# Summing the gated expert rows of a token: six rows or all eight on TensorE

## The chip, the cores and the metric

The kernel runs on one core of one Trainium2 chip. The metric is the device time of one execution in microseconds (us); lower is better. The time before is the median of three runs.

## What is computed

Two layers of a transformer-like trunk are computed for 512 tokens of width 1024, in float32: a Mamba-2 mixer in layer 0, forgetting attention in layer 1, and behind each a mixture of experts (MoE) with 64 experts, of which each token uses eight, and one shared expert. Cut to the part that the change touches:

```python
# per layer; t: (512, 1024) tokens
_, eidx = lax.top_k(jnp.where(emask, sel, -jnp.inf), TOP_K)          # TOP_K = 8 experts of a token
wsel = jnp.take_along_axis(scores, eidx, axis=1)
wsel = wsel / jnp.sum(wsel, axis=-1, keepdims=True) * ROUTED_SCALE   # its eight gates
out = (silu(t @ ws1) * (t @ ws3)) @ ws2                              # shared expert
out = out + sum over the eight chosen experts e of gate[t, e] * expert_e(t)
x = layer_norm(DN_ALPHA * x + (1 + gate2) * out, ln2_g, ln2_b)
```

## The kernel before

Tokens stand in four tiles of 128 (`t` = 0 to 3), one token to a partition. In the expert loop every expert's 128-row result is scattered by an indirect transfer into a DRAM tensor, `expert_rows` (`part_dram`), so that the eight results of a token lie side by side: row `8 * token + k`. When all are written, the **combine** follows, once in each layer. It is written out by hand; every engine has its own instruction stream and they meet at semaphores.

- **The sync engine (SP)** loads the eight rows of each token back, a tile at a time in two halves of four rows each, 2048 KB a half (L2230). There are two buffers, `part[0]` and `part[1]`, for four tiles. From tile 2 on the load of the first half waits until TensorE has read the first half of tile t - 2 (`part_read`), and that of the second half until TensorE has finished tile t - 2 (`("parts", l, t - 2, 1)`) and VectorE has passed its own reads of that tile (`dve_step`, L2228). Behind the last of these loads in SP's order stand, in layer 0, the router weights and the key/value weights of the attention (L2239, L2242), and in layer 1 the output (L2250).
- **ScalarE** makes, for each tile and each row number k below `PE_ROWS`, a 128x128 diagonal matrix of that row's gates from the identity (L1207), in `gdiag`, and counts up `gdiag_ready` after each tile. It then waits to take the square roots of the layer norm.
- **TensorE** multiplies each diagonal with the rows of that number and adds them up in PSUM: per tile two banks of 512 columns, first half of the rows first (L822). It runs through the tiles in order and waits, for each half, for its transfer only; before a tile also for `gdiag_ready` and for its two PSUM banks, used two tiles earlier.
- **VectorE** adds the rows from `PE_ROWS` on by itself: per row one multiply-and-add over 128x1024 from SBUF into `SH`, which holds the shared expert's and the residual's part (L1782). Then it adds both PSUM banks to `SH` (L1789), takes the statistics of the layer norm, and normalises and scales the tile (L1502 to L1517).
- **GpSimd** adds the norm's bias (L1961) and counts up `x_ready`. In layer 0 TensorE's next work, transposes of the new `X` (L471), waits for that; in layer 1 the output does.

The three loops over the row number:

```python
# TensorE, per tile t and half h
for k in range(PART_HALF * h, min(PART_HALF * (h + 1), PE_ROWS)):
    mm = pe.matmul(psum[:, banks[n], :], gdiag[:, PE_ROWS * t + k, :],
                   part[t % 2][:, k, 512 * n:512 * n + 512],
                   start=(k == 0), stop=(k == PE_ROWS - 1))
# ScalarE, per tile t
for k in range(PE_ROWS):
    ins = act.activation(gdiag[:, PE_ROWS * t + k, :], ident[:, :], ACT.Copy, scale=gk[:, t, k:k + 1])
# VectorE, per tile t, ahead of the two adds from PSUM
until_part(dve, l, t, 1)
for i in range(PE_ROWS, TOPK):
    step(dve.scalar_tensor_tensor(SH[:, t, :], part[t % 2][:, i, :], gk[:, t, i:i + 1], SH[:, t, :], ALU.mult, ALU.add))
    settle()
```

Of the kernel before, what the change touches and what calls it, by code (L numbers as in the profile page):

```python
# [63 lines left out]
RING = 3  # L64
SLOTS = 8
YROWS = 4
PE_ROWS = 6
NOWHERE = 2 * S * TOPK


def trunk(nc, x, c, ada_w, ada_b, ln1_g, ln1_b, ln2_g, ln2_b, ssm_w_in, ssm_conv_w, ssm_conv_b,
# [4 lines left out]
    with ctx:  # L76
# [10 lines left out]
        def view(kb, *dims):  # L87
            n = 1
            for d in dims:
                n *= d  # L90
            v = arena[:, int(kb * KB):int(kb * KB) + n]
            names = "abcd"[:len(dims)]
            if len(dims) == 1:
                return v
            return v.rearrange(f"p ({' '.join(names)}) -> p {' '.join(names)}",
                               **dict(zip(names[1:], dims[1:])))
# [52 lines left out]
        part = [view(95, TOPK, D), view(16, TOPK, D)]  # L149
        gdiag = view(127, T * PE_ROWS, P)  # L150
        lnrow_moe = [view(80, D), view(84, D)]
# [273 lines left out]
        def _(pe):  # L425
# [218 lines left out]
            def experts(l):  # L644
# [168 lines left out]
                for t in range(T):  # L813
# [4 lines left out]
                    for h in range(2):  # L818
                        until_part(pe, l, t, h)
                        for n in range(2):  # L820
# [4 lines that stand above are left out]
                            if h:  # L825
# [151 lines left out]
        def _(act):  # L977
# [172 lines left out]
            def experts(l):  # L1150
# [54 lines left out]
                for t in range(T):  # L1205
                    for k in range(PE_ROWS):
                        ins = act.activation(gdiag[:, PE_ROWS * t + k, :], ident[:, :], ACT.Copy, scale=gk[:, t, k:k + 1])  # L1207
                    ins.then_inc(gdiag_ready, 1)
# [1072 lines left out]
```

## Time and profile before

| | us |
|---|---|
| median of three runs (2188.43 to 2189.36) | 2188.58 |
| the profiled execution's own time | 2188.76 |
| its span, first to last instruction | 2186.9 |
| TensorE busy in it | 1942.8 (89%) |
| VectorE busy | 970.4 (44%) |
| ScalarE busy | 514.0 (24%) |
| GpSimd busy | 638.3 (29%) |

The mean granted TensorE clock of that execution is 0.948 of full speed. Times in the rows are microseconds from the start of the span. The combine of layer 0 lies at about 1168 to 1227, that of layer 1 at about 2125 to 2187, the end. A float32 matmul call over 512 columns stands in the trace as two weight loads and two matmul records; 4 tiles of 12 calls are 96 records a layer. The ends of matmuls are modelled, the starts of weight loads are not said to be.

### The profile page before, as it was taken

To read this page: it belongs to the slowest core of one execution; us is meant where nothing else is said; L and a number is where in the kernel's file an instruction comes from. 1 tells how busy PE (TensorE), PEld (TensorE's weight loads), DVE (VectorE), ACT (ScalarE), POOL (GpSimd) and SP (SyncE) were. 2 spreads that over 40 slices of the span, in tenths; PEclk is the share of its full clock that TensorE was granted. 3 is DMA by queue.
4 is the path that set the end of the run, shared out by engine and by line. 5 is a ranking of instruction groups with operands and counts; after the bars stand their busy time and mean duration, and the time that the engine had idled before them with its cause. 6 is when DMAs were issued, how large, how long until landed. Compare 5 with 4: busy or idle time off the path is not lost.

```text
span 2186.9 us, 28808 instructions
## 1 busy us (share of the span) xinstructions
PE 1942.8 (89%) x10092; PEld 1320.9 (60%) x10092; DVE 970.4 (44%) x2205; ACT 514.0 (24%) x1159; POOL 638.3 (29%) x854
## 2 busy tenths in 40 slices
PE   2899999888978789999997899989967799998978
PEld 2544444775435678887774544477545688887753
DVE  4677744675044752222234501067364922222336
ACT  3333310653002112221111101066212122221220
POOL 3333300362013364443331200011041454443422
PEclk9899999999996899999998799999977999999999
DMA  9566465100127489999997522100064699999977
GB/s 336 209 237 231 154 231 192 39 1 1 58 61 237 123 257 308 298 294 298 300 307 300 193 77 77 39 1 1 20 194 132 183 291 300 304 309 312 309 239 321
DMA packets 389508, 424.92 MB, mean 194 GB/s; under 512 B 33572, under 2 KB 300068, under 8 KB 387364
## 3 DMA queue, kind: packets, MB, share of 16 engines
q1 hardware_dynamic: 351396, 352.28, 49.6%
q0 software_dynamic: 38016, 71.39, 9.0%
q8 instruction: 57, 0.93, 0.2%
q14 instruction: 39, 0.32, 0.0%
HBM read 417.26 MB, written 73.40 MB: 224 GB/s over the span
## 4 chain that ended last, share of the span: by engine, by line
PE 48%; SPq 26%; DVE 10%; issue 5%; POOL 4%; DMA 3%; ACT 2%; POOLq 0%; DVEq 0%; ACTq 0%
SPq L2189 15%; SPq L2186 10%; PE psum L638 5%; PE psum L543 5%; PE psum L529 5%; PE psum L729 4%; PE psum L822 4%; DVE arena L1617 3%; PE psum L853 3%; PE psum L967 3%; PE psum L890 3%; PE psum L873 3%; DVE arena L1313 2%; PE psum L741 2%; PE psum L668 1%
## 5 line engine op out<-in xcount | busy, mean ns | idle before, releaser
L729 PE MATMUL psum<-arena 128*128 128x128 f32 x4096 | 486.6, 277 | 25.8 <-DMA arena<-in_moe_w_dram 24.6
L729 PEld LDWEIGHTS psum<-arena 128*128 128x128 f32 x4096 | 471.9, 193 | 33.9 <-issue 26.3
L1169 ACT ACTIVATE arena<-psum 128x512 f32<-128x512 f32 x256 | 139.4, 594 | 505.9 <-PE psum L715 487.3
L741 PE MATMUL psum<-arena 128*128 128x512 f32 x512 | 242.0, 595 | 0.2
L1689 DVE TENSOR_TENSOR arena<-arena,psum 128x128 f32<-128x128 f32 x128 | 36.7, 286 | 458.9 <-PE psum L729 458.9
L1700 DVE TENSOR_TENSOR arena<-psum,arena 128x512 f32<-128x512 f32 x256 | 176.0, 691 | 76.2 <-PE psum L741 74.0
L1999 POOL TENSOR_TENSOR passed<-ones 128x1 f32<-128x1 f32 x256 | 50.3, 197 | 464.9 <-DVE arena L1700 454.0
L529 PE MATMUL psum<-arena 128*128 128x512 f32 x384 | 175.6, 619 | 0.0
L715 PEld LDWEIGHTS psum<-ident,arena 128*128 128x128 f32 x1024 | 122.2, 143 | 77.2 <-issue 64.4
L1313 DVE SCALAR_TENSOR_TENSOR arena<-arena,condT 128x512 f32<-128x512 f32 x126 | 150.7, 1196 | 11.9 <-DMA arena<-in_ada_w_dram 7.5
L715 PE MATMUL psum<-ident,arena 128*128 128x128 f32 x1024 | 136.5, 278 | 11.8 <-DMA arena<-h_rows,idx 11.8
L2014 POOL DMA_INDIRECT arena<-h_rows,idx x128 | 134.9, 1054 | 22.7 <-issue 7.1
L2023 POOL DMA_INDIRECT expert_rows<-arena,idx x128 | 129.8, 1014 | 29.7 <-issue 28.7
L1961 POOL TENSOR_TENSOR arena<-arena 128x1024 f32<-128x1024 f32 x16 | 45.2, 2823 | 303.4 <-DVE arena L1517 303.4
L529 PEld LDWEIGHTS psum<-arena 128*128 128x128 f32 x384 | 75.9, 200 | 92.7 <-issue 92.7
L741 PEld LDWEIGHTS psum<-arena 128*128 128x128 f32 x512 | 87.4, 191 | 63.0 <-issue 62.0
L1617 DVE TENSOR_SCALAR arena<-slot_no,arena 128x128 bf16<-128x128 bf16 x512 | 115.1, 306 | 23.0 <-PE psum L694 22.9
L1922 POOL TENSOR_TENSOR arena<-arena 128x2048 f32<-128x2048 f32 (+1 forms) x20 | 73.1, 3657 | 161.9 <-ACT arena L1025 161.1
L638 PE MATMUL psum<-arena 128*128 128x512 f32 x256 | 112.0, 600 | 4.8 <-issue 2.8
L980 ACT ACTIVATE arena<-psum 128x512 f32<-128x512 f32 x60 | 35.8, 597 | 331.1 <-PE psum L543 103.3
L543 PE MATMUL psum<-arena 128*128 128x512 f32 x256 | 111.8, 594 | 0.0
L822 PE MATMUL psum<-arena 128*128 128x512 f32 x192 | 88.0, 621 | 24.9 <-DMA arena<-expert_rows 24.9
(244 smaller groups left out, 2391.3 us busy)
## 6 DMA issues: line engine op xcount, KB each, us to landing
arena<-in_moe_w_dram SPq DMA_DIRECT2D x384, 512.0 KB
arena<-in_ada_w_dram SPq DMA_DIRECT2D x32, 1024.0 KB, 5.3
arena<-expert_rows SPq DMA_DIRECT2D x16, 2048.0 KB, 13.9
arena<-in_ssm_w_in_dram SPq DMA_DIRECT2D x10, 2048.0 KB, 10.3
arena<-in_ada_w_dram SPq DMA_DIRECT2D x8, 2048.0 KB, 11.4
arena<-in_ssm_w_out_dram SPq DMA_DIRECT2D x4, 2048.0 KB, 9.2
arena<-in_kv_w_dram SPq DMA_DIRECT2D x4, 2048.0 KB, 16.5
arena<-in_kv_ada_w_dram SPq DMA_DIRECT2D x4, 1024.0 KB, 5.6
```

The costliest lines, as they stand in the source:

```text
L529: mm = pe.matmul(ps[:, :], w[:, k, P * j:P * j + P], HT[:, k, :], start=(k == 0), stop=(k == KC - 1))
L543: mm = pe.matmul(ps[:, :], HT[:, k, P * t:P * t + P], w[:, k, :], start=(k == 0), stop=(k == KC - 1))
L638: mm = pe.matmul(ps[:, :], xbcT[:, k, tok(t)], w[:, k % KC, :], start=(k == 0), stop=(k == XT - 1))
L715: mm = pe.transpose(psum[:, b, P * j:P * j + P], xg[u % 4][:, P * k:P * k + P], ident[:, :])
L729: mm = pe.matmul(psum[:, b, 0:P], w[:, k, :], xeT[u % 2][:, k, :], start=(k == 0), stop=(k == KC - 1))
L741: mm = pe.matmul(psum[:, b, :], aT[u % 2], exp_w[u][:, 2, 512 * n:512 * n + 512], start=True, stop=True)
L822: mm = pe.matmul(psum[:, banks[n], :], gdiag[:, PE_ROWS * t + k, :], part[t % 2][:, k, 512 * n:512 * n + 512], start=(k == 0), stop=(k == ...
L1313: ins = dve.scalar_tensor_tensor(ada_acc[0], ada_dve[:, k, :], condT[:, k:k + 1], ada_acc[0], ALU.mult, ALU.add)
L1617: ins = dve.tensor_scalar(onehot[e % 4][:, t, :], slot_no[:, :], pos[:, t, e:e + 1], None, ALU.is_equal)
L1700: dve.tensor_tensor(yrow[u % YROWS][:, cols_], psum[:, b, :], g2bc[:, cols_], ALU.mult).then_inc(drained[b], 1)
L2186: sp_.dma_start(exp_w[u][:, n, :].rearrange("p (k f) -> p k f", k=KC), src.rearrange("o (k p) f -> p (o k) f", p=P)).then_inc(exp_in[u], 16)
L2189: sp_.dma_start(exp_w[u][:, 2, :], src.rearrange("o f d -> f (o d)")).then_inc(exp_in[u], 16)
```

## The change

One constant is raised:

```diff
@@ -64,7 +64,7 @@
 RING = 3
 SLOTS = 8
 YROWS = 4
-PE_ROWS = 6
+PE_ROWS = 8
 NOWHERE = 2 * S * TOPK
```

Through it, in each tile: TensorE's second half has four row numbers in place of two for each of its two PSUM banks, so that a tile has 16 matmul calls in place of 12; ScalarE makes 8 diagonals in place of 6; VectorE's loop over rows is empty, and only its wait for the second half's transfer and the two adds from PSUM are left. `gdiag` grows from 12 to 16 KB a partition, into a place that the expert weights of slot 3, already under its old end, and the layer norm's gate row of the mixer hold at other times. SP's wait for VectorE's reads (L2228) is passed by an older count.

## Rows read from the trace of the kernel before

**Rows 1.** Chain of waits, 1150 to 1320: start, us, what.
```profile
1168.37 7.25 DMA arena<-expert_rows
...
1175.75 44.27 PE psum L822 x96
...
1220.05 0.70 DVE arena L1789
...
1227.58 1.98 PE psum L471 x8
...
1231.20 13.81 PE psum L842 x64
1245.01 57.32 PE psum L853 x128
```

**Rows 2.** Weight loads of L822 in 1181.5 to 1219.2, grouped: busy, mean ns | idle.
```profile
L822 PEld LDWEIGHTS psum<-arena 128*128 128x128 f32 x88 | 16.6, 190 | 21.2 <-issue 21.2
```

**Rows 3.** Busy time of each engine by stretch, layer 0; clock, DMA share, GB/s last.
```profile
1175.70:1181.50 5.80, 5.75 (x7) 2.49 (x8) 0.86 (x1) 0.00 (x0) 0.00 (x0) 0.52 0.96 405
...
1188.40:1198.70 10.30, 10.30 (x25) 4.56 (x24) 9.09 (x11) 0.20 (x1) 3.31 (x1) 1.00 1.01 430
...
1209.00:1219.40 10.40, 10.40 (x25) 4.56 (x24) 9.68 (x12) 0.20 (x1) 3.32 (x1) 1.00 1.05 376
```

**Rows 4.** The same by stretch, layer 1.
```profile
2132.60:2137.00 4.40, 4.33 (x5) 1.85 (x6) 0.00 (x0) 0.00 (x0) 0.00 (x0) 0.51 0.95 406
...
2155.20:2165.50 10.30, 10.30 (x25) 4.56 (x24) 9.50 (x12) 0.20 (x1) 3.32 (x1) 1.00 1.01 431
```

**Rows 5.** Instructions in order of time, 1204 to 1228, VectorE and GpSimd.
```profile
1204.30 4.57 DVE L1782 SCALAR_TENSOR_TENSOR arena<-arena,gk 128x1024 f32<-128x1024 f32 x2
...
1214.71 4.56 DVE L1782 SCALAR_TENSOR_TENSOR arena<-arena,gk 128x1024 f32<-128x1024 f32 x2
...
1219.31 1.44 DVE L1789 TENSOR_TENSOR arena<-psum,arena 128x512 f32<-128x512 f32 x2
1220.83 1.29 DVE L1502 BATCH_NORM_STATS2 bn<-arena 128x6 f32<-128x512 f32 x2
...
1225.17 2.35 POOL L1961 TENSOR_TENSOR arena<-arena 128x1024 f32<-128x1024 f32 x1 [6.97 <-DVE arena L1517]
```

**Rows 6.** Weight loads in order of time, the last one of L822 in each layer.
```profile
1218.99 0.19 PEld L822 LDWEIGHTS psum<-arena 128*128 128x128 f32 x1 [0.24 <-issue]
...
2175.40 0.19 PEld L822 LDWEIGHTS psum<-arena 128*128 128x128 f32 x1 [0.24 <-issue]
```

**Rows 7.** VectorE at the end of the combine of layer 1, in order of time.
```profile
2175.71 1.44 DVE L1789 TENSOR_TENSOR arena<-psum,arena 128x512 f32<-128x512 f32 x2
```

**Rows 8.** Who waited for whom, 1165 to 1232: us in total, times, longest.
```profile
PE psum L822 <- DMA arena<-expert_rows: 12.3, 1, 12.3
DVE arena L1789 <- PE psum L822: 5.3, 3, 4.2
```

**Rows 9.** ScalarE in order of time, layer 0.
```profile
1160.95 7.11 ACT L1207 ACTIVATE arena<-ident,gk 128x128 f32<-128x128 f32 x24 [2.75 <-DVE gk L1676]
1168.08 1.28 ACT L1137 ACT_TABLE_LOAD   x1
1191.58 0.20 ACT L1137 ACTIVATE sd<-sd 128x1 f32<-128x1 f32 x1 [22.21 <-DVE sd L1507]
```

**Rows 10.** SP's issues in order of time, layer 0.
```profile
1185.60 0.32 SPq L2230 DMA_DIRECT2D arena<-expert_rows  x1
...
1200.18 16.60 SPq L2242 DMA_DIRECT2D arena<-in_kv_w_dram  x3
```

**Rows 11.** L2230 in 1185 to 1186, one issue: from issue to landing.
```profile
DMA to landing us min/median/max: 13.4/13.4/13.4
```

**Rows 12.** L2242, all three issues: from issue to landing.
```profile
DMA to landing us min/median/max: 15.1/17.8/20.2
```

## The prediction

> **What bounds the kernel now.** I began with the chain of waits around the combine of layer 0 [rows 1]. The reader is to see one piece of TensorE, L822, that lasts 44.27 us, starts when the first half tile has landed (1168.37 + 7.25 and a little) and ends where VectorE's last add from PSUM begins. After it the chain runs through the layer norm of the last tile, its bias, the transposes (L471) and straight back into TensorE: L842, then L853.
>
> One piece can still hide gaps, so next come the weight loads, whose starts are recorded, unlike the ends of matmuls. 88 of them stand in the part of L822 that runs at full clock, with 16.6 us busy and 21.2 us between them [rows 2]: (16.6 + 21.2) / 88 = 0.4295 us from one to the next. The idle part is put down to "issue", to no other engine. By stretch, a tile of 24 records takes 10.30 us, which is 24 times the same price, at a granted clock of 1.00, that is 2.4 GHz [rows 3]; in layer 1 likewise [rows 4].
>
> Those rows show why this place is hard to read: in the same 10.30 us VectorE is busy for 9.09 to 9.68 us, and the transfers run at a DMA share of about 1.0 with some 430 GB/s. Three resources lie within a tenth of each other. VectorE's order of time shows its part: the two multiply-and-adds of a tile take 4.57 us, and the next pair begins 10.4 us after the last [rows 5]. What decides among the three is who waits for whom [rows 8]: TensorE waited for a transfer once, for 12.3 us, ahead of the first tile, and for nothing else in L822; VectorE waited for TensorE in three adds. So TensorE's stream is unbroken, and the other two keep up with it, just.
>
> **The change part by part.** *TensorE, added.* Four more calls a tile, each two records: 8 records a tile, 32 a layer, 64 in both. At 0.4295 us this is 13.74 us a layer and **27.5 us** in all. From above: L853, with 128 such records in 57.32 us, its slow start included [rows 1], gives 0.448 us, so 28.7 us. From below there is no cheaper row of this form; a record can only become cheaper if something held it up, and the stream shows nothing that did. The new calls stand at the end of each tile, in a stream already at full clock, so I take 0.4295.
>
> One page speaks against this price. The Trainium skill, "TensorE: Matmul & The Clock Gate", section "Back-to-back issue gap", gives about 131 ns as sustained spacing of matmuls of 512 columns paired with weight loads. Taken for a record, the added work would be 64 x 0.131 = 8.4 us and a tile 4.2 us, far below VectorE's and the transfers' pace, so that the change could gain. The trace has 0.4295 us for a record here; the measurement decides.
>
> *VectorE, removed.* Two multiply-and-adds a tile. They would be worth something only behind the last matmul of the last tile, since before it TensorE sets the pace. There the pair starts at 1214.71 and takes 4.56 us, the two adds from PSUM start at 1219.31, so the second at about 1219.31 + 0.72 = 1220.03 [rows 5]. TensorE's last weight load started at 1218.99 [rows 6], and the chain has its last sum at 1220.02 [rows 1]: pair and matmuls arrived together. Without the pair the second add still waits for TensorE: nothing gained. From below: were the modelled end wrong and the sum there as soon as the last weights are in (1218.99 + 0.19 = 1219.18), the add could have come 0.85 us earlier, 1.7 us in both layers. Layer 1 has the same picture, adds at 2175.71 [rows 7] and last weight load at 2175.40 [rows 6]. I take 0 and keep 1.7 for the range. After the change VectorE needs 10.3 - 4.57 = 5.7 us of a tile of 13.7 and cannot be late.
>
> *ScalarE, added.* 24 diagonals take 7.11 us, 0.296 us each [rows 9]; 8 more take 2.4 us. They end at 1170.4 in place of 1168.1 and the table load behind them at 1171.8; TensorE starts at 1175.75, and the first square root is due at 1191.58. The first transfer hides them; with that cover gone they would cost at most 2.4 us a layer.
>
> *Transfers and SP.* TensorE's first half of a tile is as before, so the load for tile 2 is issued at 1185.60 as now [rows 10]; it took 13.4 us [rows 11], landing at 1199.0, when TensorE was just arriving (tile 2 begins at about 1198.7). Now TensorE comes 3.4 us later: transfers gain slack, and a few tenths of waiting may vanish, 0.3 us a layer at most. The last half waits for the end of tile 1, two longer tiles later: 2 x 3.43 = 6.9 us. Behind it in SP's queue are the key/value weights, so 1207.0 in place of 1200.18 [rows 10]; with the longest landing, 20.2 us [rows 12], the first is in at 1227. L853 wants it at 1245.01 now [rows 1] and at 1258.7 then. VectorE's own reads of `part` are gone, so L2228 never holds a load.
>
> *GpSimd and the rest.* The bias add of the last tile, 2.35 us, had no multiply-and-add beside it [rows 5] and stays. Banks, buffers and what follows stand as before, only later.
>
> *Clock.* Each layer's L822 starts at about half clock: the slow stretch is 5.8 us in layer 0 at 0.52 [rows 3] and 4.4 us in layer 1 at 0.51 [rows 4]. Its length differs by 1.4 us between two like places, worth 0.7 us; everything behind layer 0's combine is moved by 13.7 us, so such stretches may fall otherwise. For three of them I allow 2 us to either side.
>
> *Sum.* 2188.76 (the profiled execution's own time, 1.86 above its span) + 27.5 = 2216.3; that execution is 0.18 above the median, so 2188.58 + 27.5 = **2216.1 us**, 1.25% slower. Bounds: 27.5 - 1.7 - 0.6 - 2 = 23.2 gives 2211.8; 28.7 + 2 = 30.7 gives 2219.3.
>
> **The rivals.** *VectorE or the transfers set the pace, and TensorE is only in step with them* (faster). For it: VectorE has hardly a gap in those stretches, and a matmul's end is modelled. It decides if a record can go in under 10.3 / 32 = 0.32 us, so that 16 calls fit in today's tile. Then transfers would lead: two halves of 2048 KB at 430 GB/s are 4.88 us each, the last of eight landing at 1175.7 + 7 x 4.88 = 1209.9; its 16 records at 0.32 take 5.1 us, to 1215.0 in place of 1220.0. That is 5 us a layer, **2178 us**. The page cited above would have it so. Against it: no TensorE wait in L822, and weight loads at an even 0.43 us. Chance 0.03.
>
> *The added calls go into time in which TensorE waits for transfers anyway* (no change, **2188.6 us**). For it: a DMA share of 1.0 and a load for tile 2 that lands just in time. Against it: the one wait is ahead of the first tile [rows 8], and its 12.3 us cannot be filled by later tiles' work. Chance 0.03.
>
> *Only layer 1 pays, because layer 0's delay is taken up behind it* (13.7 us, **2202.3 us**). It needs L853 or later work to wait for a transfer with a start of its own. The key/value weights were in by about 1220, some 25 us before L853, and the chain is TensorE from 1231.20 on [rows 1]. Chance 0.03.
>
> *The longer stretch loses the full clock.* Were the 64 records at 1.2 GHz, 0.86 us each, they would cost 55 us: **2243.6 us**. The rows show 1.00 through the whole stretch once reached. Chance 0.02.
>
> **How the numbers follow.** The forecast gets the remaining 0.89. Range 2211 to 2220: the sum's bounds, rounded outward; it leaves out the rivals, 0.11, and a little of its own. A change of 0.2%, 4.4 us, is about what a measurement can tell from none: faster 0.03, same 0.03, slower 0.94.
>
> **What would show it.** In the changed profile: 128 records of L822 a layer, weight loads still 0.43 us apart, the piece in the chain near 44.3 + 13.7 = 58.0 us; L1782 gone; VectorE idle before every L1789 with TensorE as releaser; one wait of TensorE for a transfer in L822, as now; the start of L842, counted from the start of L822, 13.7 us later (55.45 now). The prediction is wrong if the spacing falls below 0.4 us, if TensorE waits for a second transfer, or if the distance from L842 to layer 1's L822 changes by more than the clock's 2 us.

## The result and the profile after

The changed kernel took 2216.74 us in the median of four runs (2204.51 to 2221.51), the kernel before 2188.51: a ratio of 1.0133, 95% interval 1.0079 to 1.0187. Run again beside the kernel before it came out at 1.0111 (1.0083 to 1.0139). It is slower: 28.2 us by the medians of the first runs and 21.5 by those of the repeat (29.1 and 24.3 by the means), where 27.5 us or 1.25% were forecast.

The chain of waits around the combine of layer 0, changed kernel (start, us, what):

```profile
1172.22 57.66 PE psum L822 x128
...
1229.90 0.70 DVE arena L1789
...
1241.05 13.80 PE psum L842 x64
```

It is the piece of [rows 1] with 128 records for 96, 57.66 us long for 44.27, and still no gap before VectorE's last add. The weight loads of its part at full clock, grouped (busy, mean ns | idle):

```profile
L822 PEld LDWEIGHTS psum<-arena 128*128 128x128 f32 x118 | 22.4, 190 | 28.2 <-issue 28.2
```

(22.4 + 28.2) / 118 = 0.4288 us a record, against 0.4295 in [rows 2]. Who waited for whom in layer 0's combine:

```profile
DVE arena L1789 <- PE psum L822: 51.8, 8, 25.2
...
PE psum L822 <- DMA arena<-expert_rows: 12.7, 1, 12.7
```

TensorE waits once for a transfer, as in [rows 8] (in layer 1 once too, 12.4 us); VectorE waits for TensorE in all eight adds where it waited in three. Busy time by stretch, one tile in each line:

```profile
1188.70:1202.40 13.70, 13.70 (x33) 6.05 (x32) 5.24 (x9) 0.20 (x1) 2.34 (x1) 1.00 1.00 429
1202.40:1216.10 13.70, 13.70 (x33) 6.05 (x33) 5.24 (x9) 0.20 (x1) 2.35 (x1) 1.00 1.02 368
1216.10:1229.80 13.70, 13.70 (x34) 6.00 (x33) 5.24 (x9) 0.20 (x1) 2.35 (x1) 1.00 0.81 297
```

Beside [rows 3] a tile takes 13.70 us for 10.30, VectorE is busy for 5.24 us of it for 9.09 to 9.68, and the transfers fall from a DMA share of 1.0 to 0.81 by the last tile: two of the three resources that were level have got slack, and the third pays.

This execution was the quickest of its four, though, with a span only 15.8 us over that of before. Split at the starts of L822 and L842, its difference is -3.5 us up to layer 0's combine, +13.4 in it, -8.2 from there to layer 1's combine and +14.2 from that to the end. The two combines account for 27.6 us; the other two terms had to be explained. Of the -3.5 us, 2.8 are one group of 32 records of L729 in layer 0's expert loop, first before, then after:

```profile
731.57 6.64 PE L729 MATMUL psum<-arena 128*128 128x128 f32 x32
731.13 3.81 PE L729 MATMUL psum<-arena 128*128 128x128 f32 x32
```

The granted clock there was 0.55 in the one execution and 1.00 in the other. The -8.2 us needed a second profile.

### The profile page after: what moved, and what is told of

Same layout as the page of the kernel before. It is cut to its first block, busy times and chain, and to the rows that moved or that the text cites. A ratio compares the mean times of both kernels' runs of the same rounds, so it can differ in the third digit from the quotient of the medians.

```text
span 2202.7 us, 28934 instructions
## 1 busy us (share of the span) xinstructions
PE 1961.9 (89%) x10156; PEld 1324.5 (60%) x10156; DVE 938.2 (43%) x2189; ACT 518.4 (24%) x1175; POOL 631.3 (29%) x854
## 4 chain that ended last, share of the span: by engine, by line
PE 48%; SPq 27%; DVE 10%; issue 5%; POOL 4%; DMA 3%; ACT 2%; POOLq 0%; DVEq 0%; ACTq 0%
SPq L2189 16%; SPq L2186 11%; PE psum L529 5%; PE psum L638 5%; PE psum L543 5%; PE psum L822 5%; PE psum L729 3%; DVE arena L1617 3%; DVE arena L1313 3%; PE psum L853 3%; PE psum L967 3%; PE psum L890 3%; PE psum L873 2%; PE psum L741 1%; DMA arena<-in_moe_w_dram 1%
## 5 line engine op out<-in xcount | busy, mean ns | idle before, releaser
L729 PE MATMUL psum<-arena 128*128 128x128 f32 x4096 | 487.4, 278 | 24.1 <-DMA arena<-in_moe_w_dram 23.8
L729 PEld LDWEIGHTS psum<-arena 128*128 128x128 f32 x4096 | 472.4, 194 | 32.3 <-issue 24.7
L741 PE MATMUL psum<-arena 128*128 128x512 f32 x512 | 242.0, 595 | 0.2
L529 PE MATMUL psum<-arena 128*128 128x512 f32 x384 | 177.9, 625 | 0.0
L822 PE MATMUL psum<-arena 128*128 128x512 f32 x256 | 115.5, 615 | 25.2 <-DMA arena<-expert_rows 25.2
L1961 POOL TENSOR_TENSOR arena<-arena 128x1024 f32<-128x1024 f32 x16 | 39.3, 2457 | 337.1 <-DVE arena L1517 337.1
L638 PE MATMUL psum<-arena 128*128 128x512 f32 x256 | 111.8, 599 | 5.2 <-issue 3.1
L543 PE MATMUL psum<-arena 128*128 128x512 f32 x256 | 111.8, 594 | 0.0
## 6 DMA issues: line engine op xcount, KB each, us to landing
arena<-in_ssm_w_in_dram SPq DMA_DIRECT2D x10, 2048.0 KB, 10.3
```

Of the source, the lines that this page charges most:

```text
L529: mm = pe.matmul(ps[:, :], w[:, k, P * j:P * j + P], HT[:, k, :], start=(k == 0), stop=(k == KC - 1))
L543: mm = pe.matmul(ps[:, :], HT[:, k, P * t:P * t + P], w[:, k, :], start=(k == 0), stop=(k == KC - 1))
L638: mm = pe.matmul(ps[:, :], xbcT[:, k, tok(t)], w[:, k % KC, :], start=(k == 0), stop=(k == XT - 1))
L729: mm = pe.matmul(psum[:, b, 0:P], w[:, k, :], xeT[u % 2][:, k, :], start=(k == 0), stop=(k == KC - 1))
L741: mm = pe.matmul(psum[:, b, :], aT[u % 2], exp_w[u][:, 2, 512 * n:512 * n + 512], start=True, stop=True)
```

## The experiments

All distances below are from the profiles: from the start of L822 to the start of L842 in layer 0, and from the start of L822 to the end of the span in layer 1 (line numbers of the kernel before; before: 55.4 and 54.2 us).

**The changed kernel again.**

> The changed kernel once more, for its spread and a second profile. If TensorE's own work sets the pace of the combine (theory): from the start of L822 to the start of L842 in layer 0 about 68.8 us (before: 55.45), from the start of L822 to the end of the span in layer 1 about 68.4 us (before: 54.23), so 13.4 to 14.2 us more in each, whatever the total is; and the total differs from one execution to the next by up to 9 us a layer through the granted clock of the router stage alone (L656 in 7.1 us at full clock, 13.6 at half). If layer 0's delay were taken up later (rival): the way from L842 to layer 1's router (901 us from L842 to layer 1's L822 before) would be shorter by about 8 to 14 us here too, with the router at the same clock as before.

Measured: 68.2 and 68.6 us, 2209.12 us in the median of six (2204.82 to 2217.94). The profiled execution had a span of 2214.6, 27.7 over before: -0.4, +12.8, +0.9 and +14.4 in the four parts. So the combines cost the same in both executions, and the -8.2 us between them was not there this time. The rival, that layer 0's delay is taken up behind it, has nothing left to stand on; what differs most between the two executions is the router stage of layer 1 (20.4 us from the first start of L656 to the last of L668 in the one, 28.2 in the other), first the one after the change, by stretch (granted clock third from the right):

```profile
1642.00:1648.70 6.70, 6.70 (x63) 6.70 (x61) 0.58 (x1) 1.24 (x1) 0.29 (x1) 1.00 1.06 373
1648.70:1662.00 13.30, 13.30 (x34) 6.04 (x33) 9.28 (x61) 2.26 (x3) 0.00 (x0) 1.00 1.12 339
```

then the repeat, in order of time:

```profile
1633.56 1.97 PE L471 MATMUL psum<-ident,arena 128*128 128x128 f32 x8 [16.37 <-POOL arena L1973]
...
1644.21 13.76 PE L656 MATMUL psum<-wr,arena 128*128 128x64 f32 x64
1657.76 15.26 PE L668 MATMUL psum<-arena 128*128 128x512 f32 x32
```

The 64 records of L656 take 7.26 us in the one, at a clock of 1.00 (2.4 GHz), and 13.76 in the other. In both TensorE had just waited 16.4 us for the rows of `H2` and then done short bursts of transposes; in one execution the clock was back before L656, in the other it was not.

**Six rows on TensorE, VectorE's two left out.**

```diff
-                    for i in range(PE_ROWS, TOPK):
+                    for i in range(TOPK, TOPK):
```

> The kernel before, six rows on TensorE, with VectorE's two rows left out of the sum. Theory: TensorE sets the pace, so VectorE's pair is worth 0 to 0.9 us a layer: 54.6 to 55.5 us from L822 to L842, 53.3 to 54.2 us from L822 to the end; total the same within 2 us. Rival (VectorE sets the pace, TensorE is in step with it): a tile falls from 10.3 us to what the transfers allow, about 9.8, and the last pair (4.56 us) vanishes from the end: about 5 us a layer less, total 2178 to 2179.

Measured: 55.3 and 54.3 us, a ratio of 1.0006 (0.9987 to 1.0026). The multiply-and-adds, eight in each layer and 16.2 us of VectorE there, could be taken away for nothing. Its waits in layer 0 say where the time went instead:

```profile
DVE arena L1789 <- PE psum L822: 37.9, 8, 23.1
```

That is the decisive run: VectorE's relief, the main thing that the change could give, was worth 0.

**Eight rows in layer 0 alone.** `ROWS_OF = (8, 6)`, indexed by the layer in the three loops.

> Eight rows on TensorE in layer 0, six in layer 1. Theory: each layer pays for itself: 68.8 us from L822 to L842 in layer 0, 54.2 us from L822 to the end in layer 1; total 13.7 us over the kernel before, about 2202. Rival (layer 0's delay is taken up behind it): total as before, about 2188.5.

Measured: 68.4 and 55.0 us; 2200.97 us beside 2187.58, a ratio of 1.0065 (1.0039 to 1.0090). Layer 0's chain has the longer piece, and TensorE in order of time in layer 1 the short one (L823 is L822 there):

```profile
1174.83 57.24 PE psum L823 x128
```

```profile
2145.64 44.48 PE L823 MATMUL psum<-arena 128*128 128x512 f32 x96 [12.34 <-DMA arena<-expert_rows]
```

13.0 us more in the one layer, by the distances, 0.8 in the other, and the whole program shows it.

**Seven rows on TensorE.** `PE_ROWS = 7`.

> Seven rows on TensorE, one on VectorE. Theory: a row number costs 4 tiles x 2 calls x 2 records x 0.4295 = 6.87 us a layer: about 62.2 us from L822 to L842, 61.2 us from L822 to the end; total +13.7, about 2202; half of the change. Rival (transfers or VectorE set the pace up to a point): less than half of the change, or nothing.

Measured: 62.6 and 60.8 us, 7.2 and 6.6 more than before; 2199.66 us, ratio 1.0067 (1.0040 to 1.0094). The chain of layer 0:

```profile
1177.31 51.36 PE psum L822 x112
...
1228.70 0.70 DVE arena L1789
```

112 records in 51.36 us lie between 96 in 44.27 and 128 in 57.66. Half of the change costs half: from six rows to eight the price is linear, with no free part on the way.

**Five rows on TensorE.** `PE_ROWS = 5`.

> Five rows on TensorE, three on VectorE: the other side of the balance. Theory: TensorE would need 8.6 us a tile, but VectorE needs 10.3 + 2.3 = 12.6 and takes over as the bound: 4 to 9 us a layer slower, total 2197 to 2206. If VectorE's work hid behind TensorE at any size (rival): 6.9 us a layer faster, total 2175.

Measured: 57.7 and 56.7 us, 2.3 and 2.5 more; ratio 1.0004 (0.9982 to 1.0025), no difference that this measurement can tell. Neither theory's figure holds in size, the sign in the combine is the theory's. VectorE in order of time, the multiply-and-adds of the first tile, then the later ones:

```profile
1185.00 3.93 DVE L1782 SCALAR_TENSOR_TENSOR arena<-arena,gk 128x1024 f32<-128x1024 f32 x3 [16.94 <-DMA arena<-expert_rows]
...
1208.63 5.88 DVE L1782 SCALAR_TENSOR_TENSOR arena<-arena,gk 128x1024 f32<-128x1024 f32 x3
1214.54 1.29 DVE L1789 TENSOR_TENSOR arena<-psum,arena 128x512 f32<-128x512 f32 x2
...
1220.10 5.89 DVE L1782 SCALAR_TENSOR_TENSOR arena<-arena,gk 128x1024 f32<-128x1024 f32 x3
```

A tile is 11.5 us on VectorE, with no gap over 0.3 us, not 12.6: a third multiply-and-add costs 1.3 us, not 2.3, because only the one that runs beside GpSimd's bias add is long (a pair took 4.57 us there, 2.60 by itself). TensorE waits for transfers between its tiles, 0.9 to 1.8 us each time. So on this side VectorE is the bound from the second tile on, as on the other TensorE.

**Eight rows at half the columns** (half of the sum left out; every transfer as in the changed kernel).

```diff
-  mm = pe.matmul(psum[:, banks[n], :], ..., part[t % 2][:, k, 512 * n:512 * n + 512],
+  mm = pe.matmul(psum[:, banks[n], 0:256], ..., part[t % 2][:, k, 512 * n:512 * n + 256],
```

> Eight rows on TensorE, but each matmul only over the first 256 of its 512 columns, so that half of the sum is left out: a call that costs half, with every transfer as in the changed kernel. Theory: a tile falls to 6.9 us on TensorE, below the 9.8 us of its transfers, which then lead; the combine ends when the last half has landed (about 41 to 42 us after the first transfer's issue) plus 8 half calls: 5 us a layer earlier than before, 50 us from L822 to L842 and 49 us from L822 to the end; TensorE waits for transfers several times; total about 2178. If VectorE or ScalarE or the order of waits, not the calls' length, made the changed kernel slow (rival): still near 68 us a layer and 2216.

Measured: 53.0 and 52.7 us; 2186.77 us, ratio 0.9984 (0.9962 to 1.0006). With the same calls, diagonals, waits and order, only shorter matmuls, the 13 us are gone, so it was the length of TensorE's work. The transfers then lead, as expected; TensorE in order of time:

```profile
1195.83 3.72 PE L822 MATMUL psum<-arena 128*128 128x256 f32 x16 [1.95 <-DMA arena<-expert_rows]
1200.76 3.69 PE L822 MATMUL psum<-arena 128*128 128x256 f32 x16 [1.22 <-DMA arena<-expert_rows]
1205.57 3.72 PE L822 MATMUL psum<-arena 128*128 128x256 f32 x16 [1.11 <-DMA arena<-expert_rows]
```

But they set a floor only 2.4 and 1.5 us below the kernel before, where 5 was expected. The last half landed 45.5 us after the first issue in layer 0 and 45.9 in layer 1, not 41 to 42; the first half alone took 7.3 to 7.4 us from its issue, where a half at 430 GB/s was put at 4.88.

**The same, with the layer norm's rows loaded later.** To find out why, the two loads of 512 KB between tile 0's and tile 1's halves were moved behind tile 1's (`if t == 1:` in place of `if t == 0:`).

> The kernel with eight rows over half of the columns (half of the sum left out), with the two rows of the layer norm, 512 KB each, loaded behind the second tile's rows in place of ahead of them. Theory: the transfers set the pace there, and these two loads in front of the second tile are why the combine is only 2.4 us shorter than before and not 5; without them the second tile's first half lands 2.4 us sooner: 50.5 us from L822 to L842 (53.0 with them) and about 50.3 us from L822 to the end (52.7). Rival (the transfers are limited by the release of the buffers, not by what stands ahead): 53 us and 52.7 us again.

Measured: 52.9 and 52.4 us; 2182.94 us, ratio 0.9960 (0.9941 to 0.9979). That theory of mine fell: the second tile came sooner (its first half was worked on 9.8 us after the first tile's, for 12.65), and TensorE waited 4.86 us for the third instead:

```profile
1187.89 3.72 PE L822 MATMUL psum<-arena 128*128 128x256 f32 x16 [1.14 <-DMA arena<-expert_rows]
1196.47 9.59 PE L822 MATMUL psum<-arena 128*128 128x256 f32 x32 [4.86 <-DMA arena<-expert_rows]
```

The rival's times came out, but the trace does not show its cause, the release of the buffers. Busy time by stretch, the wait for the third tile (DMA share and GB/s last):

```profile
1192.00:1196.50 4.50, 0.03 (x1) 0.06 (x1) 4.04 (x9) 0.20 (x1) 2.34 (x1) 0.79 0.99 413
```

The transfers were as busy in that wait as in the stretches around it (a DMA share of 0.96 to 1.08, 407 to 442 GB/s, from 1173 to 1206): the layer norm's 1 MB had only moved from ahead of the second tile to ahead of the third. So 52.4 to 53 us is the floor of these bytes at this rate. Whether a third buffer would lower it was not tried; a share of about 1.0 speaks against it.

**The clock kept up ahead of the router.** While TensorE waits for the router's rows it multiplies the identity into an unused PSUM bank, in both layers:

```diff
+                    if t == 0:
+                        pe.wait_ge(drained[3], uses[3])
+                    for _ in range(56 if t == 0 else 6):
+                        pe.matmul(psum[:, 3, 0:P], ident[:, :], ident[:, :], start=True, stop=True)
                     pe.wait_ge(h2_ready, T * l + t + 1)
```

> The kernel before, with matmuls of the identity into an unused PSUM bank while TensorE waits for the rows of the router (56 calls ahead of the first tile, 6 ahead of each other one), in both layers: it computes the same. Theory of the clock: the wait of 16.4 us lets the granted clock fall to half, and L656 and L668 then take 29.8 us where they need 20.9 at full clock; with the filling they run at full clock in both layers: 9 us a layer, about 2170. Rival (the router stage is bound by its operands, not by the clock): no change, 2188.5.

> The changed kernel with the same filling. Theory: the price of the change is in the combine alone, so 27.5 us over the kernel before with the filling, about 2198, and the spread of the changed kernel's times shrinks, as its router stage no longer depends on where the clock stands. Rival (part of the difference between the two kernels is clock luck): a difference clearly under or over 27.5 us between the two filled kernels.

Measured: six rows 2171.28 us (four runs, 2166.55 to 2172.47), 16.6 us under the kernel before by the medians, a ratio of 0.9907 (0.9880 to 0.9934); eight rows 2199.10 us (ten runs, 2195.89 to 2202.80). The router stage of layer 1 with six rows, in order of time, first in the kernel before, then filled:

```profile
1633.68 13.75 PE L656 MATMUL psum<-wr,arena 128*128 128x64 f32 x64
1647.22 16.46 PE L668 MATMUL psum<-arena 128*128 128x512 f32 x32
```

```profile
1594.21 12.67 PE L650 MATMUL psum<-ident 128*128 128x128 f32 x112
...
1620.63 7.26 PE L660 MATMUL psum<-wr,arena 128*128 128x64 f32 x64
1627.73 13.95 PE L672 MATMUL psum<-arena 128*128 128x512 f32 x32
```

L660 and L672 (L656 and L668 before) take 20.4 us from the first start to the last in both layers of both filled kernels; in the profile of before it was 29.4 us in both. The difference of the filled kernels is 2199.10 - 2171.28 = 27.8 us (29.0 by the means): with that clock out of the way, the price of the change is what two combines show. (Their two profiled executions differ by 23.3 us: about 27 in the combines, -3.7 elsewhere.) Eight rows spread over 6.9 us here, and over 17.0 (first runs) and 13.1 (repeat) unfilled.

**Six rows, filled ahead of the combine too.** To the filled six-row kernel, 40 such calls while TensorE waits for the first rows, and the layer norm's rows behind tile 1's.

> Six rows on TensorE, the filling ahead of the router as in the filled kernel, and two more edits: 40 calls of filling while TensorE waits for the first rows of the combine, so that L822 starts at full clock, and the layer norm's rows loaded behind the second tile's. Theory: with transfers, TensorE and VectorE within a tenth of each other, each alone would be worth nothing, both together are worth what the slow start costs, at most 2.5 us a layer: 53 us from L822 to L842 (55.4), 52 us from L822 to the end (54.2), total about 2167 against 2171 of the filled kernel. Rival (VectorE's 10.3 us a tile is the floor behind it): 54.5 us and 53.5 us, total about 2170.

Measured: 54.6 and 55.5 us, where the filled kernel had 55.1 and 54.6; 2175.00 us (2168.02 to 2180.28), ratio 0.9935 (0.9912 to 0.9957): no gain over the filled kernel. L822 started at full clock and then waited for transfers. VectorE waited too, in the first tile of each layer, for the layer norm's rows, which this run itself loads later (layer 0, then layer 1; L1525, L1790 and L1797 are L1517, L1782 and L1789 of the kernel before):

```profile
1180.21 1.23 DVE L1525 TENSOR_TENSOR arena<-arena 128x1024 f32<-128x1024 f32 x1 [2.55 <-DMA arena<-in_ln_b_dram]
2129.09 1.22 DVE L1525 TENSOR_TENSOR arena<-arena 128x1024 f32<-128x1024 f32 x1 [3.99 <-DMA arena<-in_ln_b_dram]
```

From there on its tiles followed each other without a gap over 0.3 us:

```profile
1191.50 4.56 DVE L1790 SCALAR_TENSOR_TENSOR arena<-arena,gk 128x1024 f32<-128x1024 f32 x2
...
1201.65 4.57 DVE L1790 SCALAR_TENSOR_TENSOR arena<-arena,gk 128x1024 f32<-128x1024 f32 x2
1206.25 1.29 DVE L1797 TENSOR_TENSOR arena<-psum,arena 128x512 f32<-128x512 f32 x2
```

10.15 us from pair to pair: the rival's pace, close to its 10.3. But the run does not test the rival's floor by itself, as one of its edits held VectorE up: the rival's 54.5 us came out in layer 0, its 53.5 in layer 1 were missed by 2.0. What the start at full clock is worth without that wait stays open. Of the kernels run here that compute the whole sum, the filled one with six rows has the lowest ratio, 0.9907; it is faster than both kernels of this case.

## Why the prediction was right

**What bounds it.** "Its stream is unbroken, and the other two keep up with it, just": shown three ways. Taking VectorE's pair away gave nothing, shortening TensorE's calls gave all of it back, one row more costs half of two.

**The term of TensorE.** 64 records at 0.4295 us were forecast, 27.5 us. They are 0.4288 us apart; the combines cost 13.4 + 14.2 = 27.6 us in one profile, 12.8 + 14.4 = 27.2 in the other, and the filled kernels differ by 27.8 in their medians. The piece in the chain, forecast at 58.0, is 57.66 us. The Trainium skill's spacing of about 131 ns ("TensorE: Matmul & The Clock Gate", section "Back-to-back issue gap") would have made it 8.4 us; the trace disagrees by a factor of 3.3 for these float32 records.

**VectorE's relief at 0, ScalarE, SP.** The first is shown by the run without the pair. For the other two there is the profile after alone, and it agrees: ScalarE's table load behind the diagonals is over at 1167.7, 4.5 us before L822 starts; SP reaches the key/value weights 31.05 us after that start for 24.43 before, 6.6 us later where 6.8 was forecast, and L853 still follows L842 at once.

**The rivals.** That VectorE or the transfers set the pace is refuted by the run without the pair, and its price was mis-sized as well: 5 us a layer was forecast, and calls of half the length gave 2.4 and 1.5. The sum for it put the last landing 7 x 4.88 = 34.2 us behind the first; it left out the layer norm's 1 MB, and the run took 38.1 us in layer 0 and 38.6 in layer 1. That one layer's delay is taken up is refuted by the run with eight rows in layer 0. The added calls were not hidden, and the long stretch kept a clock of 1.00.

**The clock term was too small.** I allowed 2 us for slow stretches, from the start of L822 only. One sign of being wrong that I had named did come: from L842 to layer 1's L822 it was 901.4 us before and 893.2 in the first profile, 8.2 less (0.9 more in the repeat). Taken at its word, it calls the prediction wrong there, and the step that failed is the clock term: not layer 0's delay was taken up, but the router stage of layer 1 took 20.4 us in that execution, 28.2 in the repeat and 29.4 in the kernel before. The profiled execution of the changed kernel drew the good side there, which hid some 8 of its 27.6 us; the first pair of profiles alone would have spoken for the rival of 2202.3.

**What was luck.** The price of the two combines, about 27 us, was forecast from its cause. That the median came out 0.6 us from the forecast was luck. Of ten executions of the changed kernel five took 2204.51 to 2210.37 us at a mean granted clock of 0.950 to 0.954, and five 2214.90 to 2221.51 us at 0.945 to 0.947. Three of the first four were of the longer kind; only two of the repeat's six were, and its median, 2209.12, lies below the range of 2211 to 2220. The kernel before shows the same: of its 17 executions beside the repeat the three shortest, 2174.06 to 2179.45 us, had 0.951 to 0.953 and all others 0.943 to 0.949. A range for one total should have held these swings.

## What to carry to other kernels

Where two engines and the transfers were level here, the one with an unbroken stream paid in full for every instruction added to it, and relief elsewhere was worth nothing; ask who waits for whom, not who is busy. Before work is shifted between level engines, take the part away that is to be shifted: if that run is no faster, shifting it cannot be. And compare stages, not only totals, when two profiles are of different executions.

## What was not expected of the hardware

A wait of 16.4 us of TensorE left the clock at 1.2 GHz for the transposes behind it and, in most profiles here, for much of the router stage: 29.4 us from the first start of L656 to the last of L668 in the kernel before, 20.4 us when TensorE was kept busy. Whether the clock came back before L656 differed between executions of one kernel (7.26 or 13.76 us for the same 64 records). How much of the spread of a kernel's times this makes is not shown: eight rows spread less when filled, but six rows filled in both places still spread over 12.3 us in six executions, all at a mean granted clock of 0.964 to 0.967.

VectorE's multiply-and-add over 128x1024 takes 1.3 us by itself; three of them take 3.93 us when GpSimd is idle and 5.88 when its bias add runs beside. The Trainium skill, "SBUF — State Buffer", section "Who interferes with whom", has a VectorE instruction with two SBUF inputs contend with a GpSimd instruction that reads SBUF; the trace agrees, with some 2 us for each such meeting. GpSimd's add is longer by it too, 3.32 us beside the multiply-and-adds of the kernel before and 2.35 without.
